# A sample's two copies moved to the head of ScalarE's step, and its products moved ahead of the chunk's numerators and state update on TensorE

**Trace summary.** How to read it: one execution, slowest core, us unless ns; L and a number is a source line. 1 busy time by engine, 2 the same in 40 slices (tenths; PEclk the granted TensorE clock), 3 DMA queues, 4 the chain that set the end, 5 groups by cost and what they waited for, 6 DMA issues and landing times.

```text
span 730.0 us, 15763 instructions; the slowest of 8 cores (722.1 to 730.0 us)
## 1 busy us (share of the span) xinstructions
PE 681.2 (93%) x4401; PEld 390.6 (54%) x4401; DVE 403.7 (55%) x942; ACT 349.9 (48%) x748; POOL 118.8 (16%) x320
## 2 busy tenths in 40 slices
PE   1899999999999999899998999998999699999995
PEld 0655555544544566665565665666675344444542
DVE  2773727338273366555565664665435446666653
ACT  2653433323232566565665665665654434444321
POOL 2550000000000111211211221221212112111120
PEclk9999999999999999999999999999999899999999
DMA  8999321011314633392294563574636966755422
GB/s 187 308 195 149 63 45 30 1 30 30 59 33 105 116 112 99 81 186 85 72 205 115 104 151 88 93 182 102 138 89 130 189 192 202 201 191 177 166 96 109
DMA packets 70931, 89.55 MB, mean 123 GB/s; under 512 B 24094, under 2 KB 59042, under 8 KB 70834
## 3 DMA queue, kind: packets, MB, share of 16 engines
q1 hardware_dynamic: 65378, 69.13, 33.7%
q0 software_dynamic: 5472, 19.42, 17.0%
HBM read 75.83 MB, written 27.85 MB: 142 GB/s over the span
## 4 chain that ended last, share of the span: by engine, by line
PE 85%; issue 4%; DMA 4%; DVE 3%; ACT 2%; POOL 0%; DVEq 0%; SPq 0%; ACTq 0%; POOLq 0%
PE ps L685 46%; PE ps L1308 16%; PE ps L986 5%; DMA yT<-xp 2%; PE ps L969 2%; PE ps L1150 2%; PE ps L1140 2%; PE ps L705 2%; PE ps L1189 2%; PE ps L1193 2%; DMA wslot<-wo 2%; PE ps L1257 1%; PE ps L1138 1%; PE ps L1049 1%; PE ps L553 1%
## 5 line engine op out<-in xcount | busy, mean ns | idle before, releaser
L685 PE MATMUL ps<-xnT,wslot 128*128 128x512 bf16 (+2 forms) x1920 | 385.9, 350 | 6.3 <-ACT reg_t L835 3.9
L685 PEld LDWEIGHTS ps<-xnT,wslot 128*128 128x128 bf16 x1920 | 169.5, 99 | 165.4 <-issue 9.2
L1308 PE MATMUL ps<-wslot,yT 128*128 128x512 bf16 x556 | 123.3, 380 | 1.0 <-DVE xnT L1338 1.0
L1233 POOL TENSOR_TENSOR stt<-stt,mhalf 128x1 f32<-128x1 f32 x68 | 37.4, 549 | 351.1 <-DVE stt L1226 351.1
L1215 DVE BATCH_NORM_STATS2 stt<-ps 128x6 f32<-128x256 f32 x68 | 29.2, 430 | 105.8 <-PE ps L1140 105.8
L1308 PEld LDWEIGHTS ps<-wslot,yT 128*128 128x128 bf16 x556 | 53.4, 98 | 63.2 <-issue 1.9
L1173 ACT ACTIVATE reg_a<-reg_a 128x514 bf16<-128x514 f32 x64 | 40.2, 628 | 59.4 <-DVE reg_a L1163 59.3
L902 DVE SCALAR_TENSOR_TENSOR yT<-ps,cst,yT 128x512 bf16<-128x512 f32 (+1 forms) x40 | 26.5, 670 | 61.7 <-ACT yT L810 59.9
L986 PE MATMUL ps<-wslot,xnT 128*128 128x256 bf16 (+1 forms) x432 | 56.0, 272 | 0.8 <-ACT kT L819 0.3
L1338 DVE TENSOR_TENSOR xnT<-ps,xnT 128x512 f32<-128x512 f32 x34 | 23.3, 688 | 50.8 <-PE ps L1308 46.1
L986 PEld LDWEIGHTS ps<-wslot,xnT 128*128 128x128 bf16 (+1 forms) x432 | 41.4, 97 | 16.1 <-issue 1.8
(11 more groups left out here) (175 smaller groups left out, 834.3 us busy)
## 6 DMA issues: line engine op xcount, KB each, us to landing
reg_a<-sC SPq DMA_DIRECT2D x64, 256.0 KB, 3.6
C_sample<-reg_a SPq DMA_DIRECT2D x64, 256.0 KB, 2.3
wslot<-wi POOLq DMA_DIRECT2D x28, 512.0 KB, 8.4
yT<-xp SPq DMA_DIRECT2D x16, 512.0 KB, 9.7
xnT<-xp SPq DMA_DIRECT2D x16, 512.0 KB, 4.8
y_prompt<-xnT SPq DMA_DIRECT2D x16, 512.0 KB, 3.3
wslot<-wo POOLq DMA_DIRECT2D x8, 512.0 KB, 10.8
C_prompt<-reg_a SPq DMA_DIRECT2D x4, 256.0 KB, 3.0
```

The source lines that it names most:

```text
L685: ins = pe.matmul(out=ps[:, bank, 0:n], lhsT=wt[:, k, f0:f0 + 128], rhs=xnT[:, k, c0:c0 + n], start=(k == 0), stop=(k == 7))
L1233: pool.tensor_tensor(out=s[:, 11:12], in0=s[:, 10:11], in1=mhalf[:, :], op=ALU.pow).then_inc(*tick("pool_pow", i))
L1308: ins = pe.matmul(out=ps[:, bank, :], lhsT=yT[:, ic, c0:c0 + 128], rhs=wt[:, o0:o0 + 512], start=(ic == 0), stop=(ic == 15))
```

**Starting point.**

- time, median of 3 runs: 730.73 us (730.03 to 730.85)
- the profiled execution: 731.5 us
- its span, on the slowest core: 730.0 us (cores: 722.1 to 730.0)
- PE busy: 681.2 us (93%)
- DVE, ACT, POOL busy: 403.7, 349.9, 118.8 us
- chain that ended last: PE 85%, issue 4%, DMA 4%, DVE 3%, ACT 2%
- PE waits at L1138 for ACT, whole span: 2.1 us in 3 waits named L1250, 1.0 us in 1 named L1173
- PE waits at L1049 for DVE L1265, whole span: 0.9 us in 3

**Reference program.**

```
num = inter * (q @ C) + s @ v            # numerators of the chunk
qn  = inter * (q @ n) + sum(s)
h   = num / max(|qn|, exp(-m_t))         # then a layer norm over the head
C_new = decay * C + (w_end * k)^T @ v    # update of the state
```

**Patch.** In ACT's step the copies kwj and Csb come first and no longer last. On TensorE the products NS and T1 of the sample come before the numerators NR and the update U; at the first position of a head the order is as it was. The waits of each operation on others are written as before, and no operation is added or removed.

```
@@ tensor_program
                 if s >= 1:
                     h1, t1 = step_of(s - 1)
                     if h1 < 4:
-                        if t1 == 0:
-                            pe_Un(pe, h1)
-                        else:
-                            pe_NR(pe, h1, t1)
-                        pe_U(pe, h1, t1)
                         if t1 == 1:
                             pe_NS(pe, h1)
                         if t1 >= 1:
                             pe_T1(pe, h1, t1 - 1)
+                            pe_NR(pe, h1, t1)
+                        else:
+                            pe_Un(pe, h1)
+                        pe_U(pe, h1, t1)
@@ scalar_program
                 h, t = step_of(s)
                 before, after = fill_of(s)
+                if s < 68 and t >= 1:
+                    act_kwj(act, h, t - 1)
+                    act_Csb(act, h, t - 1)
                 for u in before:
                     act_unit(act, u)
...
                 for u in after:
                     act_unit(act, u)
-                if s < 68 and t >= 1:
-                    act_kwj(act, h, t - 1)
-                    act_Csb(act, h, t - 1)
```

More of the change, by code:

```diff
@@ L1435, in tensor_program @@
                     if h1 < 4:
[L1436 to L1440, removed]
                         if t1 == 1:
```

**Forecast.** The prediction took TensorE to set the pace in the loop, its matmuls following without a gap in an ordinary step. It summed 730.7 + 2.5 lost - 1 gained = 732.2 us, range 728.6 to 735.5.

**After the run.** Change in run time: +0.96%.

With the change the kernel took 736.2 and 737.4 us, where the kernel before took 730.4 us (median of 4); executions in which one die ran at a lower clock are left out, here and below. The ratio is 1.0096, interval 1.0067 to 1.0125, so 6 to 7 us were lost. The direction was as forecast, the size was outside the range.

A forecast was written before the change was run, and what follows sets the result against it.

The forecast's parts named there:

- The mechanism, said beforehand: Ordinary loop step: numerators and VectorE's statistics come 0.44 us later, against 0.38 us of slack; ScalarE's order hardly matters.
- 0.06 us less than the delay: Ordinary step, scores behind L1265: slack of 0.38 us (0.62 less 0.24) against numerators 0.44 us later.
- Some 40 steps: Ordinary steps of the first three heads, counted by the code; together they were to lose 2.5 us.
- the fourth head: Last head's steps: longer fill ahead of the scores, so nothing was to be lost there.
- The gain of 1 us: TensorE's waits at the numerators, 2.1 + 1.0 us: 1 us counted as gained, as saved time becomes longer waits at L1049.

**Why the prediction was right in kind and too small in size.**

**The main cause.** The new order on TensorE puts the sample's products, 0.44 us, ahead of the numerators. VectorE's chain starts at the numerators: statistics, state update, then the two multiplications (L1265) that empty the PSUM bank that the next scores (L1049) need. The scores came to wait for them, so an ordinary step went from 5.60 to 5.72 us. Of the 7.05 us that the loop of steps lost (median of the cores), 5.14 lie in the 36 ordinary steps, at positions 2 to 8 and 11 to 15 of the first three heads. With TensorE's new order alone the kernel took 735.6 us (ratio 1.0106 to the kernel before, at 728.3 us beside these runs), with ScalarE's new order alone 728.1 us (0.9998). With the whole change and VectorE's multiplications moved ahead of its state update the ordinary step was 5.61 us again and the time 729.7 us (1.0025); the same move without the change left the time as it was (1.0002). And with TensorE's order as it had been, but 0.74 us more work on VectorE ahead of the multiplications, the step rose to 5.95 us and the time to 741.9 us (1.0165).

**The mechanism, said beforehand: right.** It was forecast that the numerators would be 0.44 us late, that the slack (how much later the multiplications may end before the scores wait for them) was a little less than that, and that ScalarE's order would not matter. All three were seen. A price of delay less slack means a threshold, and there is one: with only half of the products ahead (0.22 us) the ordinary step stayed at 5.61 us.

**The step that failed: "0.06 us less than the delay", as the cost of one step.** The prediction took the delay of 0.44 us less a slack of 0.38 us, and for some 40 steps made 2.5 us of it; the 36 ordinary steps lost 5.14. An ordinary step lost 0.12 us, for two reasons. The slack was 0.37 us (3.70 us from the numerators to the scores before, 3.33 once the chain sets it) and the delay 0.44: this part, 0.07 us, was right. The term that the prediction put at nothing is that TensorE starts up again more slowly after scores that waited. From the scores to the first matmul after the fill it took 1.90 us before (385.38 to 387.28) and 1.96 after (388.64 to 390.60). This goes with the wait and not with the order: with TensorE's order untouched and VectorE's chain made longer, so that the scores waited, it was 1.96 us too (384.71 to 386.67); with the change's order and the multiplications moved ahead, so that they did not wait, 1.90 (379.35 to 381.25). The weight loads show where it comes in. Of the kernel before and after, the loads of the scores:

```profile
385.27 0.21 PEld L1049 LDWEIGHTS ps<-qT,kT 128*128 128x128 bf16 x2
```

```profile
388.61 0.13 PEld L1049 LDWEIGHTS ps<-qT,kT 128*128 128x128 bf16 x2 [0.15 <-issue]
```

Before, the first load started 0.11 us ahead of its matmul (385.38); after, 0.03 us ahead (388.64), behind the wait. The trace also has TensorE's wait instructions, by the code two for the scores and two for the fill behind them. Before, the first three were through by 385.08, while the matmuls ahead of the scores still ran, and the fourth came at 385.45; after, the first was through at 388.43, just after the multiplications' end at 388.39, and the others only behind it, at 388.54, 388.66 and 388.77, with the first load of the fill at 388.84. So the fill came 0.23 us after the scores (388.64 to 388.87) instead of 0.18 (385.38 to 385.56). The Trainium skill, "TensorE: Matmul & The Clock Gate", section "Step-by-step: what each phase is for", says that TensorE pulls weight loads ahead of matmuls in flight, in two cases that it names (row groups that do not conflict, or a load into the background weight buffer). The load of 385.27 agrees, with matmuls of L986 still in flight; the load of 388.61 was not pulled ahead of the wait.

**The count of steps.** "Some 40 steps" at one price was too even. The 36 ordinary steps lost 5.14 us (median of the cores), 0.14 us each on average: 23 of them 0.11 to 0.20, and three 0.37 to 0.47, about the full delay; with half of the products ahead these three lost 0.20 to 0.29, so they had little or no slack. Four of the 36 have longer fill (7.5 to 8.3 us) and lost 0.17 to 0.37 all the same. Two kinds of steps outside this count also lost the delay. The three steps behind the narrow one (position 10), where the scores were set by VectorE's chain already before, went from 7.2 to 7.6 us at a granted clock of 1.00. And the fourth head, which was to lose nothing for its longer fill, kept its long steps of 8.5 us, but its first step lost 0.44 us on every core. With these, some 6.7 of the 7.05 us are accounted for, by an estimate at full clock: 5.14, four times 0.44, less the 0.2 us gained in the narrow steps.

**The gain of 1 us: too high.** The prediction counted 1 of the 3.1 us of waits at the numerators as gained. In the step with narrow fill the wait of 0.69 us at the numerators turned into a longer wait at the scores, 0.67 us instead of 0.19, as was said; these steps gave back 0.2 us in all three heads together. In the last head one step became 0.69 us shorter and the next 0.7 us longer (median of the cores). So the time saved at the numerators went into the next wait nearly in full.

**What stays open.** With VectorE's multiplications moved, the kernel with the change was still 0.25% slower than the kernel before (interval 0.09 to 0.41%). The ordinary steps are not the reason. The move also delays the state update, and the ends of heads shifted, one step by 1.2 us; this was not taken apart. With half of the products ahead it was 0.31% slower, and this was not taken apart either. That the slower start comes from the queued wait instructions was read from the trace and not tried.

**What to carry to other kernels.**

An engine that is over 90% busy can still be one step away from a loop through another engine: before work is put ahead of an operation, follow that operation to the next thing on the same engine that waits for it, and compare the slack there with the delay. Here a reorder whose delay exceeded the slack cost the difference in every step (0.07 us) and a restart on top (0.06 us); below the slack the ordinary step stayed as it was (5.61 us). Filling a wait is a gain only if nothing later on that chain ends the step, and when the step is to be reordered all the same, the engine that closes the loop can be reordered with it.

**What the runs showed of the hardware.**

A stall of some 0.1 us before matmuls need not appear as a wait of TensorE: in the kernel after, the list of waits has 4.5 us in 9 waits at the scores, while the idle time that ends in "issue" rose from 3.3 us in 8 to 12.5 us in 39, all of the 12.5 on the weight loads.

The granted clock decided more than the change in one kind of step. In the step of head 1 that follows the narrow one, TensorE waited 1.25 and 0.64 us on both cores shown below, of the kernel before. Stretches from one scores to the next, core 3 and then core 1 (columns: stretch, us, busy time of PE, PEld, DVE, ACT, POOL, granted clock, DMA share, GB/s):

```profile
396.16:404.69 8.53, 6.57 (x62) 5.41 (x62) 4.36 (x14) 4.70 (x14) 0.95 (x3) 0.80 0.28 79
```

```profile
395.73:402.93 7.20, 5.24 (x62) 4.08 (x63) 3.76 (x12) 4.76 (x14) 0.95 (x3) 1.00 0.35 101
```

On core 3 part of the stretch ran at the lower level, 1.2 GHz (a pair of the sample's matmuls took 0.64 us there, and 0.38 in other steps), and it took 1.33 us longer. The same waits were followed by a fall on one core and by none on the other, so steps were compared here at the same granted clock, and not whole cores.
